# One loop over chunks for norm, transposes and Mamba-2 units, a second loop for the own tiles, and four modulation rows summed in attention

## What was changed

Two modulation rows (scale and shift of the first norm) are computed at the start and read back as columns. Norm, transposes, all projections of x, B and C, the convolution, dt and the state are one loop over chunks: in the slots of chunk c the engines also norm the tiles of chunk c+2 and transpose chunk c+1. B and C are projected once per group. Scale and shift are applied when a transposed tile is evicted, so `hT` is two chunk buffers, and each chunk is stored from there. The first tap of the convolution moved to ScalarE. dt is projected for 16 heads at once, and the state is updated once per chunk of 512 tokens. Outputs of the nine own tiles, for 16 heads at once, with the z projection, are a second loop. Their decay rows and the skip term are on GpSimd. The other four modulation rows are formed during attention: ScalarE scales a piece of `w_ada`, GpSimd adds it to a sum, and a matmul with ones sums over partitions. `w_in` comes in pre-arranged copies (`w_ssm`, `w_z`, `w_dt`).

```diff
+    walk = [(tc, r, u) for tc in range(-2, 8) for r, u in enumerate(chunk_units(tc))] + [(8, r, None) for r in range(5)]
...
+    def norm_square(act, t):
+        act.wait_ge(*x_in.landed(t))
+        act.activation(out=junkN, in_=xt[t % 2], func=AF.Square, scale=D ** -0.5, accum_out=rstd[:, t:t + 1])
+    def norm_rstd(pool, t):
+        pool.tensor_scalar(out=rstd[:, t:t + 1], in0=rstd[:, t:t + 1], scalar1=EPS, scalar2=None, op0=ALU.add)
+        pool.tensor_tensor(out=rstd[:, 32 + t:33 + t], in0=rstd[:, t:t + 1], in1=mhalf, op=ALU.pow)
+    def norm_scale(act, t):
+        act.activation(out=xn[c % 2][:, (t % 4) * 2048:(t % 4 + 1) * 2048], in_=xt[t % 2], func=AF.Copy, scale=rstd[:, 32 + t:33 + t])
+    def turn_evict(e, marks, tc, q):     # two of 512 columns per q, ScalarE for even q, VectorE for odd q
...
+            if e_is_act(q):
+                e.activation(out=out, in_=src, func=AF.Identity, scale=gsT[:, kc:kc + 1], bias=shc[tc % 2][:, kc:kc + 1])
+            else:
+                e.tensor_scalar(out=out, in0=src, scalar1=gsT[:, kc:kc + 1], scalar2=shc[tc % 2][:, kc:kc + 1], op0=ALU.mult, op1=ALU.add)
+    def loop_pe(pe):                     # per slot: a unit, the turn of unit k-2, 8 transposes of x, at times D, DT, SUF
+        for k, (tc, r, u) in enumerate(walk):
...
+                for kc in range(16):
+                    mm = pe.matmul(PS[B_M[n % 2]][:, :], wxv[W_AT[u]][:, kc, :], hTv[tc % 2][:, kc, :], start=(kc == 0), stop=(kc == 15))
...
+            if 0 <= tc + 1 < 8 and r == n_r - 1:
+                for q in range(8):
+                    pe.wait_ge(*(la if q % 2 == 0 else lv).at("he", c, 2 * q + 1))
...
+                for t in range(4):
+                    for kc in range(16):
+                        mm = pe.matmul(PS[B_DT][:, t * 16:(t + 1) * 16], hTv[c % 2][:, kc, t * 128:(t + 1) * 128], wdtv[:, kc, :], start=(kc == 0), stop=(kc == 15))
+    def loop_act(act):
...
+                act.activation(out=ubuf[n % 3][:, 4:516], in_=ps[:, :], func=AF.Copy)
+                act.activation(out=cv[n % 2], in_=ps[:, :], func=AF.Identity, scale=cw_ssm[:, ct * 4 + 3:ct * 4 + 4], bias=cb_ssm[:, ct:ct + 1])
...
+                act.activation(out=silu_out(kk), in_=src, func=AF.Silu)          # of unit k-1
...
+                if r in (1, 3, 5, 7):
+                    norm_square(act, 4 * c + r // 2)
+                if r in (2, 4, 6, 8):
+                    norm_scale(act, 4 * c + r // 2 - 1)
+    def loop_dve(dve):
...
+                for jj in range(1, 4):
+                    dve.scalar_tensor_tensor(out=cv[n % 2], in0=ub[:, 4 - jj:516 - jj], scalar=cw_ssm[:, ct * 4 + 3 - jj:ct * 4 + 4 - jj], in1=cv[n % 2], op0=ALU.mult, op1=ALU.add)
+    def own_sp(sp):
+        for n in range(8):
+            sp.dma_start(out=wzst[n % 2], in_=w_z[n])
+    def own_decay_rows(pool, i):
+        for c in range(4):
+            pool.tensor_tensor(out=blk(lhsD[i % 2][:, c * 512:(c + 1) * 512], 4), in0=umat.unsqueeze(1).to_broadcast([128, 4, 128]), in1=AA[:, i * 16 + c * 4:i * 16 + c * 4 + 4].unsqueeze(2).to_broadcast([128, 4, 128]), op=ALU.mult)
+    def own_dve(dve):                    # per tile: Xo, 2 Gm, 16 of MT, 4 of the state, 2 yf, 2 y0, y1, y
...
+                    dve.scalar_tensor_tensor(out=MT[c][:, r * 128:(r + 1) * 128], in0=EL[n % 2][:, r * 128:(r + 1) * 128], scalar=dtA[:, i * 16 + hd:i * 16 + hd + 1], in1=Gm[i % 2][:, (c // 2) * 128:(c // 2 + 1) * 128], op0=ALU.mult, op1=ALU.mult)
# attention: 128 pieces, one for every third step
+    LATE = [2, 3, 4, 5]
+    def piece_step(n):
+        return 4 + 3 * n
...
+                    sp.dma_start(out=wP[n % NWP], in_=w_ada_v[:, kc, m * D + half * 1024:m * D + (half + 1) * 1024])
...
+                act.activation(out=wP[n % NWP], in_=wP[n % NWP], func=AF.Copy, scale=sc_silu[:, n % 32 // 2:n % 32 // 2 + 1])
...
+                        pool.tensor_tensor(out=accP[:, half], in0=accP[:, half], in1=wP[n % NWP], op=ALU.add)
...
+                pe.matmul(ps[:, :], ones32, accP[:, c * 512:(c + 1) * 512], start=True, stop=True)
...
-            meet(pe, 3)                 # ten fences become five; each engine alike
-            ssd_pe(pe)
+            loop_pe(pe)
+            meet(pe, 1)
+            own_pe(pe)
+            meet(pe, 2)
             heads_pe(pe)
```

More of the change, by code:

```diff
@@ L1 @@
-import math
 import numpy as np
@@ L208, in bcast, with blk, per_head @@
         return src_row.partition_broadcast(128)[:, 0, :]
-    e32 = M.tile("e32", 2048, F32)
+    def blk(ap, n):
+        return ap.rearrange("p (n c) -> p n c", n=n)
+    def per_head(ap, n):
+        return ap.unsqueeze(2).to_broadcast([128, n, 64])
     M.off = base0
+    hT = [M.tile("hT%d" % i, 16 * 512, BF16) for i in range(2)]
+    hTv = [blk(b, 16) for b in hT]
+    hT23 = M.tile("hT23", 2048, BF16)
+    hT23v = blk(hT23, 16)
+    dtA = M.tile("dtA", 144, F32)
+    AA = M.tile("AA", 144, F32)
@@ new lines, in build_nc @@
+    BTo = [M.tile("BTo%d" % g, NOWN * 128, BF16) for g in range(2)]
+    CTo = [M.tile("CTo%d" % g, NOWN * 128, BF16) for g in range(2)]
+    Btoko = M.tile("Btoko", NOWN * 256, BF16)
+    S32 = M.tile("S32", 1024, F32)
+    gsT = M.tile("gsT", 16, F32)
+    mhalf = M.tile("mhalf", 1, F32)
+    shT = M.tile("shT", 16, F32)
+    xtok_at = M.off
+    xtok = M.tile("xtok", NOWN * 1024, BF16)
+    xn_at = M.off
+    xn = [M.tile("xn%d" % i, 4 * 2048, BF16) for i in range(2)]
+    x_at = M.off
+    xt = [M.tile("xt%d" % i, 2048, F32) for i in range(2)]
@@ new lines, in build_nc @@
+    wx_at = M.off
+    wx = [M.tile("wx%d" % u, 2048, BF16) for u in range(12)]
+    wxv = [blk(w, 16) for w in wx]
+    wdt = M.tile("wdt", 256, BF16)
+    wdtv = blk(wdt, 16)
+    ubuf = [M.tile("ubuf%d" % i, 516, F32) for i in range(3)]
+    cv = [M.tile("cv%d" % i, 512, F32) for i in range(2)]
+    su = [M.tile("su%d" % i, 512, BF16) for i in range(3)]
+    halo = M.tile("halo", 48, F32)
+    Btok = M.tile("Btok", 1024, BF16)
+    Btokv = Btok.rearrange("p (g t n) -> p g t n", g=2, t=4)
+    Xd = [M.tile("Xd%d" % g, 2048, BF16) for g in range(2)]
@@ new lines, in build_nc @@
+    Xdv = [x.rearrange("p (t h c) -> p t h c", t=4, h=8) for x in Xd]
+    rstd = M.tile("rstd", 64, F32)
+    shc = [M.tile("shc%d" % i, 16, F32) for i in range(2)]
+    dtx, dtn, dtl, dtt, At, dec, wt = (M.tile(n, 64, F32) for n in ("dtx", "dtn", "dtl", "dtt", "At", "dec", "wt"))
+    etot = [M.tile("etot%d" % i, 16, F32) for i in range(2)]
+    end1a = M.off
+    junkN = M.tile("junkN", 2048, BF16)
+    M.off = xtok_at
+    wst1 = [M.tile("wst1%d" % i, 2048, F32) for i in range(2)]
+    assert M.off <= xn_at
@@ L214, in build_nc @@
+    M.off = base0 + 16384
+    modc = M.tile("modc", 64, F32)
+    assert M.off <= base0 + 32768
+    M.off = wx_at
     NWA = 6
-    M.off = base0 + 8192
     wA = [M.tile("wA%d" % i, 2048, F32) for i in range(NWA)]
+    M.off = base0 + 16384 + 256
     mrow = M.tile("mrow", 2048, F32)
+    assert M.off <= base0 + 32768
+    UNITS = ["B0", "B1"] + ["x%d" % u for u in range(8)]
+    UNITS_C = ["B0", "B1", "C0", "C1"] + ["x%d" % u for u in range(8)]
+    CT_OF = dict([("x%d" % u, u) for u in range(8)] + [("B0", 8), ("B1", 9), ("C0", 10), ("C1", 11)])
@@ new lines, in chunk_units, with unit @@
+    def chunk_units(tc):
+        return [None] * 10 if tc < 0 else UNITS_C if tc >= 5 else UNITS
+    walk = [(tc, r, u) for tc in range(-2, 8) for r, u in enumerate(chunk_units(tc))] + [(8, r, None) for r in range(5)]
+    NW = len(walk)
+    when = {(tc, r): k for k, (tc, r, u) in enumerate(walk)}
+    unit_at = {(tc, u): k for k, (tc, r, u) in enumerate(walk) if u}
+    def unit(k):
+        return walk[k][2] if 0 <= k < NW else None
+    units = [k for k in range(NW) if unit(k)]
+    nth = {k: n for n, k in enumerate(units)}
@@ L219, in build_nc @@
+    turns = [k for k in units if unit(k)[0] != "C"]
+    tth = {k: n for n, k in enumerate(turns)}
+    B_M, B_TT, B_H, B_D, B_DT = [0, 1], 2, [3, 4], [5, 6], 7
+    x_in = Loads(nc, "x_in", 2)
+    ws_in = Loads(nc, "ws_in", 2)
+    hT_out = Loads(nc, "hT_out", 2)
     consts_in = nc.alloc_semaphore("consts_in")
-    set_a = Steps(nc, "set_a", [("silu",), ("aexp",)])
-    set_v = Steps(nc, "set_v", [("ident",), ("eall",), ("aneg",)] + [("mkc", i) for i in range(5)] + [("mk", i) for i in range(5)])
+    wdt_in = nc.alloc_semaphore("wdt_in")
@@ new lines, in ada_sp @@
+        for n in range(0, 16 * len(FIRST), 2):
+            i = n // 16
+            if n % 16 == 0:
+                if i > 0:
+                    sp.wait_ge(modv_out, 16 * i)
+                sp.dma_start(out=mrow[0:1, :], in_=b_ada[0:1, FIRST[i] * D:(FIRST[i] + 1) * D]).then_inc(brow_in, 16)
+            ada_load(sp, n)
+        sp.wait_ge(modv_out, 16 * len(FIRST))
+        sp.dma_start(out=modc[:, 0:16], in_=modv[0].rearrange("(k p) -> p k", p=128), allow_slow_non_contiguous=True).then_inc(modc_in, 16)
@@ new lines, in ada_sp @@
```

(163 more changed lines are left out.)

1044 lines of the change are left out of this document (510 added, 534 removed).

## What the kernel has to compute

```python
mod = silu(c) @ w_ada + b_ada                       # [2048] -> six rows of 2048
shift_m, scale_m, gate_m, shift_f, scale_f, gate_f = split(mod, 6)
h = rms_norm(x, norm_mix_g) * (1 + scale_m) + shift_m
q, k, v, xs, z, bmat, cmat, dt_raw = split(h @ w_in)
attn = rms_norm(moba_attention(q, k, v, rel_bias), attn_norm_g)   # 8 heads of 128, block-sparse
# Mamba-2: 16 heads of 64, 2 groups, state 128
xbc = silu(causal_dwconv(concat([xs, bmat, cmat]), width=4))      # 1024 + 256 + 256 channels
dt = softplus(dt_raw + dt_bias); A = -exp(a_log) * dt
# per head: S_t = exp(A_t) * S_{t-1} + B_t (dt_t x_t);  y_t = C_t S_t + d_skip * x_t
ssm = group_rms_norm(y * silu(z)) * ssm_norm_g
x = x + gate_m * (concat([attn, ssm]) @ w_out)
h = rms_norm(x, norm_ffn_g) * (1 + scale_f) + shift_f
x = x + gate_f * ((silu(g) * val) @ w_down)         # g, val = conv3(h @ w_up)
return rms_norm(x, final_norm_g)
```

## Baseline

| | us |
|---|---|
| median of 3 runs | 5235.42 |
| lowest and highest run | 5212.11, 5462.56 |
| the profiled execution | 5218.17 |
| its span on the slowest core | 5216.6 |
| TensorE busy, whole span | 3227.1 (62%) |
| VectorE busy | 2218.0 (43%) |
| ScalarE busy | 1390.5 (27%) |
| GpSimd busy | 669.4 (13%) |

### Its profile

How to read it: one execution, slowest core, us unless ns; L and a number is a source line. 1 busy time by engine, 2 the same in 40 slices (tenths; PEclk the granted TensorE clock), 3 DMA queues, 4 the chain that set the end, 5 groups by cost and what they waited for, 6 DMA issues and landing times.

```text
span 5216.6 us, 66885 instructions; the slowest of 8 cores (5187.3 to 5216.6 us)
## 1 busy us (share of the span) xinstructions
PE 3227.1 (62%) x23048; PEld 1924.2 (37%) x23048; DVE 2218.0 (43%) x3627; ACT 1390.5 (27%) x3062; POOL 669.4 (13%) x321
## 2 busy tenths in 40 slices
PE   7775111444354235434446999999725679999787
PEld 1111110222122222212224677677513356666333
DVE  0002551333333433333331666666724457776003
ACT  0001230222122112202220666666732222222001
POOL 0000000000000000000001333333301122222320
PEclk9887555666667566656667999999867789999899
DMA  8665225000200010020006555545152244442745
GB/s 261 212 210 174 99 103 179 1 2 5 53 1 2 24 33 1 3 55 1 2 6 231 197 191 193 193 176 182 37 187 85 78 169 147 153 154 97 254 161 182
DMA packets 164912, 585.83 MB, mean 112 GB/s; under 512 B 17576, under 2 KB 96056, under 8 KB 112712
## 3 DMA queue, kind: packets, MB, share of 16 engines
q1 hardware_dynamic: 141020, 488.70, 27.3%
q10 hardware_dynamic: 23564, 92.86, 5.4%
HBM read 532.70 MB, written 48.82 MB: 111 GB/s over the span
## 4 chain that ended last, share of the span: by engine, by line
PE 52%; DVE 19%; DMA 11%; ACT 8%; issue 7%; SPq 1%; DVEq 1%; ACTq 0%; POOL 0%; POOLq 0%
PE ps L1376 12%; PE ps L524 8%; PE ps L265 6%; DVE cv L668 4%; PE ps L1457 4%; PE ps L899 4%; PE ps L904 3%; DMA wst<-w_in 3%; PE ps L545 3%; PE ps L924 2%; PE ps L935 2%; PE ps L1331 2%; PE ps L950 2%; DMA wA<-w_ada 2%; DVE h L357 1%
## 5 line engine op out<-in xcount | busy, mean ns | idle before, releaser
L1376 PE MATMUL ps<-h2T,wu 128*128 128x342 bf16 x4224 | 615.7, 308 | 10.0 <-POOL wu L1365 10.0
L1376 PEld LDWEIGHTS ps<-h2T,wu 128*128 128x128 bf16 x4224 | 408.8, 97 | 216.8 <-issue 10.2
L972 ACT ACTIVATE Pb<-ps,bneg 114x256 bf16<-114x256 f32 x912 | 385.3, 475 | 202.9 <-DVE bneg L1036 184.5
L524 PE MATMUL ps<-hT,wx 128*128 128x512 bf16 x1024 | 265.5, 425 | 247.1 <-DVE wzd L643 247.1
L265 PE MATMUL ps<-wA,sc_silu 128*1 128x512 f32 x768 | 341.4, 607 | 106.9 <-DMA wA<-w_ada 106.9
L1036 DVE TENSOR_REDUCE bneg<-ps 114x2 f32<-114x512 f32 (+1 forms) x472 | 315.2, 671 | 209.9 <-PE ps L924 181.3
L1101 POOL CAST wk<-wst 128x2048 bf16<-128x2048 f32 x8 | 15.1, 1890 | 2852.3 <-DMA wst<-w_qkv 2770.7
L534 PE MATMUL ps<-cst,xhT 128*128 128x128 f32 x256 | 67.8, 418 | 475.1 <-ACT xhT L602 475.1
L899 PE MATMUL ps<-hTb,wk 128*128 128x512 bf16 x1024 | 269.2, 396 | 35.7 <-DMA hTb<-hTd 34.6
L1113 POOL TENSOR_TENSOR dg<-ident,wsel 114x1824 bf16<-114x1824 bf16 (+3 forms) x72 | 214.7, 2981 | 537.8 <-ACT wsel L977 514.9
L1457 PE MATMUL ps<-wd,aT 128*128 128x512 bf16 x1056 | 238.4, 388 | 54.3 <-DVE tmpD L1527 32.0
(11 more groups left out here) (183 smaller groups left out, 5086.8 us busy)
## 6 DMA issues: line engine op xcount, KB each, us to landing
hTb<-hTd SPq DMA_DIRECT2D x64, 2048.0 KB, 8.6
wu<-w_up SPq DMA_DIRECT2D x88, 1024.0 KB, 4.8
wA<-w_ada SPq DMA_DIRECT2D x48, 1024.0 KB, 8.0
wA<-w_ada ACTq DMA_DIRECT2D x48, 1024.0 KB, 7.1
wd<-w_down SPq DMA_DIRECT2D x44, 1024.0 KB, 5.3
xt<-xl SPq DMA_DIRECT2D x32, 1024.0 KB, 4.8
wst<-w_in SPq DMA_DIRECT2D x24, 1024.0 KB, 5.6
wst<-w_qkv SPq DMA_DIRECT2D x24, 1024.0 KB, 6.9
```

Of the source, the lines that this page charges most:

```text
L524: mm = pe.matmul(ps[:, :], wsrc[u][:, kc, :], hTv[:, kc, tc * 512:(tc + 1) * 512], start=(kc == 0), stop=(kc == 15))
L972: act.activation(out=Pb[n % 2][0:TQ, (b + j) * 256:(b + j + 1) * 256], in_=src[0:TQ, j * 256:(j + 1) * 256], func=AF.Exp, bias=bneg[n % 3] ...
L1376: mm = pe.matmul(PS[m % 8][:, 0:342], wv[:, kc, :], h2Tv[:, kc, part * 342:(part + 1) * 342], start=(kc == 0), stop=(kc == 15))
```

## Forecast, written ahead of the run

The prediction took a chain of waits, with no engine full, to bound the stretch the change acts on. 5235 less 1775 ahead of attention, plus 75 to 100, gave 3535 to 3560 us; predicted 3550, 8 in 10 between 3400 and 3760.

## Timing with the edit

The kernel now needs 32.3% less time.

| | before | after |
|---|---|---|
| median of 3 runs, us | 5235.42 | 3538.08 |
| lowest and highest, us | 5212.11, 5462.56 | 3535.61, 3540.23 |
| after divided by before | | 0.6773 (95% interval 0.6736 to 0.681) |
| span of the slowest core in the profile, us | 5216.6 | 3534.1 |

What follows compares the result with a forecast made beforehand.

Steps and rivals of the forecast that it cites:

- The bound named before the change: Where the change acts, modulation rows through Mamba-2 passes, a chain of waits bounds the kernel and no engine is full.
- the 99.8 us of TensorE's waiting: First Mamba-2 pass: TensorE waits 99.8 us before its first products, for VectorE's weight casts; read as small steps awaiting each other.
- Modulation rows and the first chunk: Ahead of the units: two modulation rows 151 us, reading back as columns about 15, first chunk's norm and transposes about 75.
- The loop: 86 units: TensorE needs about 57 us per ten-unit chunk, other engines less; 65 us for ten units, 72 for twelve, 541 us.
- The stall before each chunk's dt product: In the loop of 86 units, a stall before each chunk's dt product, included in 65 us for ten units.
- Own tiles: Stage before attention: a fetch of the z weights, 35 us, then nine times about 18 us: 200 us.
- Attention: 128 extra pieces; GpSimd's 2 to 3 us each delay the diagonals TensorE waits for; 50 to 100 us charged.
- The way to the other side: Not faster only if engines' waits stay in line: 86 units at 25 us, about 5200 us; within 2% 0.01, slower 0.01.
- The sum: Whole kernel: 5235 - 1775 + 75 to 100, or 3535 to 3560 us; attention starts near 990 instead of 2765 us.

## Afterwards

### Why the prediction held, and which of its terms did not

**The main cause.** The kernel became faster chiefly because the engines now work at the same time where they used to take turns. Between the modulation rows and attention, TensorE, VectorE, ScalarE and GpSimd were together busy 2218 us in 2311 before the change (0.96 engines at a time, two or more at once for only 311 us) and 1597 us in 864 after it (1.85, two or more at once for 542 us). With no work added, but TensorE made to wait in each slot until ScalarE and VectorE had ended the slot before, the kernel took 4006.94 us against 3538.08. A unit (the projection of 128 channels over 512 tokens with its convolution) then took 11.2 us instead of 5.90; it took 11.8 us before the change. So 457 of these 469 us, by which the loop became longer, are the overlap of the engines across slots alone. The norm, transposes and store of the activations took 400 us by themselves before; now 91 us pass before the first unit, and with the norm of 24 of 32 tiles left out the kernel took 3531.2 us, 7 less or 0.2%, so nearly all of the rest of the norm, 94 us of ScalarE's time, is hidden in the slots.

The 1445 us by which norm and Mamba-2 became shorter can be divided as follows. The first and third lines come from the chains of waits before and after, the second is shown by the kernel in which TensorE waited in each slot, and the last two are worked out and were not tried alone.

| part | us |
|---|---|
| norm, transposes and store under the loop (400 - 91) | 309 |
| 86 units at 5.90 instead of 11.2 us (457 in the loop of that kernel) | 456 |
| weight fetches at the start of four passes (853.6 to 901.8 us, and three of 46) | 187 |
| 22 fewer B and C units at the old 11.8 us, and 0.6 us for each of the others | 311 |
| rest, mainly the own tiles for 16 heads at once | 182 |

The fourth line is worth so much only at the old pace. With the matmuls of B and C run twice in the new loop, as many as before, the kernel took 54 us more, 2.5 us for a set. That run repeated the matmuls alone and not the copies, convolution and Silu behind them, so what 22 whole units would cost in the new loop was not measured.

**The bound named before the change: right, with a wrong proof.** It said that a chain of waits bounds the stretch and no engine is full. That the kernel took 4006.94 us with the waits put back and no work added bears it out. But the 99.8 us of TensorE's waiting that were given as a sign of small steps waiting for each other are one wait before the pass's first matmul, over the store of the activations and the fetch of the weights. The small steps show in other rows: from 905 to 1300 us TensorE was idle for 209 of 395 us, 150 of them until ScalarE's Silu of a unit was done.

**Modulation rows and the first chunk: right.** Forecast were 151 us, 15 for reading the columns back and 75 for the first chunk, 241 in all; the first unit started at 244.4 us.

**The loop: right in kind, a little too dear.** Forecast were 541 us, with TensorE as the pace; measured were 507. The five chunks of ten units took 322.7 us against a forecast of 325, and the first of twelve units 71 against 72. The last two chunks, 57.5 and 55.7 us, were forecast at 72 each; in their slots nothing is normed any more, and in the last nothing is transposed. TensorE was busy 82% of the loop, and its unit matmuls waited 2.7 us in 410. The stall before each chunk's dt product was forecast, and it is there. From the changed kernel's timeline at the end of a chunk:

```profile
430.18 0.99 DVE L424 TENSOR_SCALAR hT<-ps,gsT,shc 128x512 bf16<-128x512 bf16 x2
...
431.63 1.86 PE L499 MATMUL ps<-wdt,hT 128*128 128x16 bf16 x64 [4.99 <-DVE hT L424]
...
433.84 6.21 PE L442 MATMUL ps<-hT,wx 128*128 128x512 bf16 x16 [0.35 <-issue]
...
440.11 3.62 PE L442 MATMUL ps<-hT,wx 128*128 128x512 bf16 x16
```

TensorE waits 4.99 us for the last eviction, and pays once more: the next unit's 16 matmuls take 6.21 us, and those of the one after 3.62. The granted clock is the figure behind the five busy times of these stretches, 0.50 from the wait on, 0.58 in the first unit and 1.00 in the second, that is 1.2 GHz and then 2.4:

```profile
430.20:433.80 3.60, 1.86 (x64) 1.79 (x64) 2.46 (x7) 0.00 (x0) 0.00 (x0) 0.50 0.02 5
433.80:440.10 6.30, 6.26 (x20) 2.40 (x21) 0.38 (x2) 0.00 (x0) 0.00 (x0) 0.58 0.00 1
440.10:443.80 3.70, 3.63 (x20) 1.49 (x17) 1.90 (x3) 3.40 (x6) 0.37 (x2) 1.00 0.00 0
```

The Trainium skill ("TensorE: Matmul & The Clock Gate", section "Wait — 56ns, not 53.3ns?") has matmuls of 512 columns 426.7 ns apart on a cold array and 215.7 on a warm one. The trace agrees: the weight loads before the slow matmuls start 0.42 to 0.43 us apart (434.65, 435.07, 435.50 us), and 3.62 us for 16 matmuls, the last of them 0.379 long, leave 216 ns from one start to the next.

**Own tiles: the term that was mis-sized.** The step "a fetch of 35 us, then nine tiles of about 18: 200" failed; the second loop took 268 us. The fetch was right (751.57 to 785.78 us), but a tile took 26. The step left out what the two z projections of a tile do in TensorE's queue, ahead of the tile's output products:

```profile
868.18 5.82 PE L742 MATMUL ps<-wz,hT 128*128 128x512 bf16 x16
...
874.13 1.28 ACT L818 ACT_TABLE_LOAD   x1 [9.23 <-PE ps L742]
875.43 0.60 ACT L818 ACTIVATE zs<-ps 128x512 bf16<-128x512 f32 x1
876.17 5.22 PE L742 MATMUL ps<-wz,hT 128*128 128x512 bf16 x16 [2.17 <-ACT zs L818]
881.23 0.40 PE L787 MATMUL ps<-xtok,MT 128*128 128x64 bf16 x8
...
881.80 0.69 DVE L891 TENSOR_TENSOR yo<-ps,yo 128x512 f32<-128x512 f32 x1 [9.08 <-PE ps L787]
```

The two z runs share one PSUM bank, so the second waits 2.17 us for ScalarE's table load and Silu. In this tile both run in part at the lower clock (5.82 and 5.22 us for 16 matmuls, at granted clocks of 0.62 and 0.68); in most tiles only the first does, and the second takes 3.61 to 3.63 us. VectorE waits 9.08 us for the products behind them. With 14 of 16 z matmuls left out the kernel took 3487.57 us, 50.5 less, and a tile 20 us. So these matmuls are 51 of the 68 us that the term was short; the other 17 were not traced to a step.

**Attention: the size held, the reason mostly did not.** Forecast were 50 to 100 us more, laid to GpSimd, whose adds of 1024 columns were priced at 2 to 3 us. They took 2.35 us, and attention became 62 us longer from one slowest core to the other, 64 to 70 on cores 4 to 7 taken one by one. But with nearly all of the adding left out, attention on core 6 took 1102.5 us instead of 1120.0, against 1051.0 before: GpSimd's adds are 17.5 us of 69, and 11 to 15 on cores 4, 5 and 7. The forecast had put the other work of the pieces at nothing. On core 6 TensorE's waits for ScalarE's copies of the transposed probabilities grew from 10.5 to 33.5 us, and were still 31.0 without the adds; ScalarE's queue now holds the scaling of 128 pieces, 1148 ns each. TensorE itself got the matmuls with ones that sum over partitions, 16.3 us. How much each would give back alone was not tried. With all six rows computed ahead and no pieces at all, attention took 1053.5 us.

**The way to the other side: mis-sized.** A time near 5200 us was given for the case that the engines' waits stay in line, at 25 us for a unit. With TensorE made to wait in each slot for ScalarE and VectorE, a unit took 11.2 us and the kernel 4007 us, still far below 5235.

**The sum.** Forecast were 1775 us saved ahead of attention and 75 to 100 given back, 3535 to 3560 us. Measured were 1745 and 62, and 3538.08 us. The loop came out 34 us shorter than its term, the second loop 68 longer and the first unit 3 later, and the 990 us given for the start of attention were 8 more than the terms add up to. Attention was charged 50 to 100 us in one sentence and 75 to 100 in the sum; with 50 the sum would begin at 3510. It also starts from the median of 5235 us, while the profile that the stages were read from spans 5216.6. The saving was put 30 us too high and the loss 13 to 38 too high, so the closeness of the sum owes something to errors that cancel.

### What to carry to other kernels

Add the busy times of all engines over a stretch and divide by its length. Where the quotient is near 1 although the engines could overlap, look whether they take turns, as here, where two or more were busy at once for only 311 of 2311 us; then putting a later item's first steps beside an earlier item's last steps can gain much without making any step shorter. Work moved under such a loop can be free while its engine stays below the busiest one, as the norm on ScalarE was here. In a stage that is already full, as attention was, added pieces cost time, and not only through the engine that looks busiest. Look also at when a wait began before taking it for a sign of many small ones. In a queue that runs in order, look at what stands ahead of the product that others wait for.

### What the runs showed of the hardware

- A short stall costs TensorE twice. In a wait of 4.99 us the granted clock fell from 0.87 to 0.50, and the next 16 matmuls of 512 columns took 6.21 us instead of 3.62. More matmuls can even raise the clock: with 22 sets of 16 added, the granted clock of the loop was 0.95 instead of 0.92, and a set cost 2.5 us instead of 3.6.
- A table load of ScalarE took 1283 ns, and the Silu behind it started 1.30 us after the load had (874.13 and 875.43 us). There ScalarE had been idle before. In the loop, where an instruction of ScalarE ended at 443.45 us, right before the load, it was the same (load at 443.46, Silu at 444.75 us). The Trainium skill ("ScalarE: Activation LUTs", section "What ACT_TABLE_LOAD costs") counts 1283 ns and a drain, about 2.66 us for every switch to a different set. The load agrees; the drain is not seen at either place, and the measurement decides here.
